# A convolution's LayerNorm statistics taken chunk by chunk, a fourth weight slot, and finer dependencies in one decoder layer

### What is the reference?

```python
def conformer_conv(u, hist, conv_w, conv_b, ln_g, ln_b, w_conv_out):
    a, gte = jnp.split(u, 2, axis=-1)
    z = a * jax.nn.sigmoid(gte)
    zc = jnp.concatenate([hist.astype(z.dtype), z], axis=1)
    y = lax.conv_general_dilated(zc, conv_w[:, None, :].astype(z.dtype), window_strides=(1,),
                                 padding='VALID', dimension_numbers=('NWC', 'WIO', 'NWC'),
                                 feature_group_count=D_CONV) + conv_b      # 31 taps, depthwise
    y = layer_norm(y, ln_g, ln_b)
    y = y * jax.nn.sigmoid(y)
    return y @ w_conv_out, zc[:, zc.shape[1] - (CONV_K - 1):]

def decoder_layer(x, p, attn_fn, conv_hist, ...):
    h = rms_norm(x, norm_mix_pre)
    q, k, v, u, gates = jnp.split(h @ w_in, IN_SPLITS, axis=-1)
    ...
    o, kv_bufs = attn_fn(q, k, v)
    a = o.reshape(B, T, ATTN_OUT_W).astype(x.dtype) @ w_attn_out
    c, conv_tail = conformer_conv(u, conv_hist, conv_w, conv_b, conv_ln_g, conv_ln_b, w_conv_out)
    g = jax.nn.sigmoid(gates).reshape(B, T, 2, D_MODEL)
    mix = (g[:, :, 0] * a + g[:, :, 1] * c) @ w_out
    x = x + rms_norm(mix, norm_mix_post)
    h2 = rms_norm(x, norm_ffn_pre)
    gg, uu = jnp.split(h2 @ w_ffn_in, 2, axis=-1)
    f = (jax.nn.silu(gg) * uu) @ w_ffn_out
    x = x + rms_norm(f, norm_ffn_post)
    x = x + jax.nn.sigmoid(rms_norm(x, ple_norm) @ w_ple_gate) * (p @ w_ple_proj)
    return x, kv_bufs, conv_tail
```

### Which lines change?

- The third buffers of `xin` and `hbb` are given up once the attention is over, and the weight ring grows from three slots to four.
- The LayerNorm statistics of a 512-row tile are no longer two long ScalarE passes over all 8 chunks and 16 matmuls after the convolution: each chunk is copied and squared by ScalarE as it leaves PSUM, and its two sums are accumulated by matmuls issued behind the next chunk's convolution. Keys of `ybuf` and `sT` are per chunk.
- The sample's convolution work at t = 0 stands ahead of the tile's convolution.
- The merge's matmuls are two operations: three products that don't need the convolution, then the one that does.
- `aT` is three buffers, and the SwiGLU output projection is three operations for each block of rows, each waiting for its own third of w_ffn_out.

```diff
-        add_wslot()
+        xin.pop().free(); hbb.pop().free()
+        add_wslot(); add_wslot()
...
-                i = rot("xin", 3)
+                i = rot("xin", len(xin))
...
-            ybuf = B("ybuf", [8, 512], F32)
-            sT = B("sT", [8, 512], BF16)
-            diag = [B("diag%d" % i, [31, 128], BF16) for i in range(2)]
-            zTs = B("zTs", [8, 542], BF16)
-            for kc in range(8):
-                P.add("dve", lambda e, kc=kc: e.tensor_copy(out=zTs.ap[:, kc, 0:541], in_=zT.ap[:, kc, 1:542]),
-                      reads=[zT.k(kc, "m"), zT.k(kc, "h")], writes=[zTs.k(kc)])
-            for kc in range(8):
-                dg = diag[kc % 2]
-                for i in range(31):
-                    P.add("dve", lambda e, dg=dg, i=i, kc=kc: e.tensor_scalar(out=dg.ap[:, i, :], in0=ident, scalar1=wT.ap[:, kc, i:i + 1], scalar2=None, op0=ALU.mult),
-                          reads=[cst.k("i"), wT.k()], writes=[dg.k(i)])
-                bank = rot("cbank", 2)
-
-                def fc(e, dg=dg, kc=kc, bank=bank):
-                    r = None
-                    for i in range(31):
-                        src = zT.ap[:, kc, i:i + 512] if i % 2 == 0 else zTs.ap[:, kc, i - 1:i - 1 + 512]
-                        r = e.matmul(out=ps(bank), lhsT=dg.ap[:, i, :], rhs=src, start=(i == 0), stop=(i == 30))
-                    return r
-                P.add("pe", fc, reads=[dg.k(i) for i in range(31)] + [zT.k(kc, "m"), zT.k(kc, "h"), zTs.k(kc)], writes=psk(bank))
-                P.add("act", lambda e, kc=kc, bank=bank: e.activation(out=ybuf.ap[:, kc, :], in_=ps(bank), func=AF.Identity, bias=vcol.ap[:, 0, kc:kc + 1], scale=1.0),
-                      reads=[vcol.k()], writes=psk(bank) + [ybuf.k()])
-                if t < 3:
-                    P.add("dve", lambda e, kc=kc: e.tensor_copy(out=zT.ap[:, kc, 0:30], in_=zT.ap[:, kc, 512:542]),
-                          reads=[zT.k(kc, "m")], writes=[zT.k(kc, "h")])
-            for dg in diag:
-                dg.free()
-            zTs.free()
-            ln_silu(ybuf.ap, [ybuf.k()], 512, sT.ap, [sT.k()], "p")
-            ybuf.free()
             if wsamp:
...
+            ybuf = B("ybuf", [8, 512], F32)
+            sT = B("sT", [8, 512], BF16)
+            diag = [B("diag%d" % i, [31, 128], BF16) for i in range(2)]
+            ybfr = [B("ybf%d" % i, [512], BF16) for i in range(3)]
+            ysqr = [B("ysq%d" % i, [512], BF16) for i in range(3)]
+            zTs = B("zTs", [8, 542], BF16)
+            for kc in range(8):
+                P.add("dve", lambda e, kc=kc: e.tensor_copy(out=zTs.ap[:, kc, 0:541], in_=zT.ap[:, kc, 1:542]),
+                      reads=[zT.k(kc, "m"), zT.k(kc, "h")], writes=[zTs.k(kc)])
+
+            def conv_a(kc):
+                dg = diag[kc % 2]
+                for i in range(31):
+                    P.add("dve", lambda e, i=i: e.tensor_scalar(out=dg.ap[:, i, :], in0=ident, scalar1=wT.ap[:, kc, i:i + 1], scalar2=None, op0=ALU.mult),
+                          reads=[cst.k("i"), wT.k()], writes=[dg.k(i)])
+                bank = rot("cbank", 2)
+
+                def fc(e):
+                    r = None
+                    for i in range(31):
+                        src = zT.ap[:, kc, i:i + 512] if i % 2 == 0 else zTs.ap[:, kc, i - 1:i - 1 + 512]
+                        r = e.matmul(out=ps(bank), lhsT=dg.ap[:, i, :], rhs=src, start=(i == 0), stop=(i == 30))
+                    return r
+                P.add("pe", fc, reads=[dg.k(i) for i in range(31)] + [zT.k(kc, "m"), zT.k(kc, "h"), zTs.k(kc)], writes=psk(bank))
+                P.add("act", lambda e: e.activation(out=ybuf.ap[:, kc, :], in_=ps(bank), func=AF.Identity, bias=vcol.ap[:, 0, kc:kc + 1], scale=1.0),
+                      reads=[vcol.k()], writes=psk(bank) + [ybuf.k(kc)])
+                ybf = ybfr[kc % 3]; ysq = ysqr[kc % 3]
+                P.add("act", lambda e: e.activation(out=ybf.ap, in_=ybuf.ap[:, kc, :], func=AF.Copy), reads=[ybuf.k(kc)], writes=[ybf.k()])
+                P.add("act", lambda e: e.activation(out=ysq.ap, in_=ybuf.ap[:, kc, :], func=AF.Square), reads=[ybuf.k(kc)], writes=[ysq.k()])
+                if t < 3:
+                    P.add("dve", lambda e: e.tensor_copy(out=zT.ap[:, kc, 0:30], in_=zT.ap[:, kc, 512:542]),
+                          reads=[zT.k(kc, "m")], writes=[zT.k(kc, "h")])
+
+            def conv_b(kc):
+                ybf = ybfr[kc % 3]; ysq = ysqr[kc % 3]
+
+                def fst(e):
+                    e.matmul(out=ps(2), lhsT=ones_bf, rhs=ybf.ap, start=(kc == 0), stop=(kc == 7))
+                    return e.matmul(out=ps(3), lhsT=ones_bf, rhs=ysq.ap, start=(kc == 0), stop=(kc == 7))
+                P.add("pe", fst, reads=[ybf.k(), ysq.k(), cst.k("o")], writes=psk(2, 3))
+
+            for kc in range(9):
+                if kc < 8:
+                    conv_a(kc)
+                if kc > 0:
+                    conv_b(kc - 1)
+            for dg in diag:
+                dg.free()
+            zTs.free()
+            ybk = [ybuf.k(kc) for kc in range(8)]
+            stt = B("stt", [3, 512], F32)
+            mean = stt.ap[:, 0, :]; var = stt.ap[:, 1, :]; rstd = stt.ap[:, 2, :]
+            P.add("act", lambda e: e.activation(out=mean, in_=ps(2), func=AF.Copy, scale=1.0 / D), reads=[], writes=psk(2) + [stt.k(0)])
+            P.add("dve", lambda e: e.tensor_tensor(out=var, in0=mean, in1=mean, op=ALU.mult), reads=[stt.k(0)], writes=[stt.k(1)])
+            P.add("dve", lambda e: e.scalar_tensor_tensor(out=var, in0=ps(3), scalar=1.0 / D, in1=var, op0=ALU.mult, op1=ALU.subtract),
+                  reads=[], writes=psk(3) + [stt.k(1)])
+            P.add("act", lambda e: e.activation(out=var, in_=var, func=AF.Sqrt, bias=epsb.ap[:, 0:1], scale=1.0), reads=[epsb.k()], writes=[stt.k(1)])
+            P.add("dve", lambda e: e.reciprocal(out=rstd, in_=var), reads=[stt.k(1)], writes=[stt.k(2)])
+            for kc in range(8):
+                P.add("dve", lambda e, kc=kc: e.tensor_tensor(out=ybuf.ap[:, kc, :], in0=ybuf.ap[:, kc, :], in1=mean, op=ALU.subtract), reads=[stt.k(0)], writes=[ybuf.k(kc)])
+                P.add("dve", lambda e, kc=kc: e.tensor_tensor(out=ybuf.ap[:, kc, :], in0=ybuf.ap[:, kc, :], in1=rstd, op=ALU.mult), reads=[stt.k(2)], writes=[ybuf.k(kc)])
+                P.add("act", lambda e, kc=kc: e.activation(out=sT.ap[:, kc, :], in_=ybuf.ap[:, kc, :], func=AF.Silu, bias=vcol.ap[:, 2, kc:kc + 1], scale=vcol.ap[:, 1, kc:kc + 1]),
+                      reads=[ybuf.k(kc), vcol.k()], writes=[sT.k(kc)])
+            sT_all = [sT.k(kc) for kc in range(8)]
+            ybuf.free(); stt.free()
+            for b_ in ybfr + ysqr:
+                b_.free()
...
-                        def fm(e, n=n, j=j, j4=j4, o_src=o_src, s_src=s_src, h_src=h_src, wga=wga, wgb=wgb):
+                        def fm1(e, n=n, j=j, j4=j4, o_src=o_src, h_src=h_src, wga=wga, wgb=wgb):
                             r = None
                             for k in range(2):
                                 e.matmul(out=ps(4, n), lhsT=w_ao.ap[:, k, 128 * j:128 * j + 128], rhs=o_src(k), start=(k == 0), stop=(k == 1))
-                            for k in range(8):
-                                e.matmul(out=ps(5, n), lhsT=w_co.ap[:, k, 128 * j:128 * j + 128], rhs=s_src(k), start=(k == 0), stop=(k == 7))
                             for k in range(8):
                                 e.matmul(out=ps(6, n), lhsT=wga.ap[:, k, 128 * j4:128 * j4 + 128], rhs=h_src(k), start=(k == 0), stop=(k == 7))
                             for k in range(8):
                                 r = e.matmul(out=ps(7, n), lhsT=wgb.ap[:, k, 128 * j4:128 * j4 + 128], rhs=h_src(k), start=(k == 0), stop=(k == 7))
                             return r
-                        P.add("pe", fm, reads=[w_ao.k(), w_co.k(), wga.k(), wgb.k()] + rk, writes=psk(4, 5, 6, 7))
+
+                        def fm2(e, n=n, j=j, s_src=s_src):
+                            r = None
+                            for k in range(8):
+                                r = e.matmul(out=ps(5, n), lhsT=w_co.ap[:, k, 128 * j:128 * j + 128], rhs=s_src(k), start=(k == 0), stop=(k == 7))
+                            return r
+                        P.add("pe", fm1, reads=[w_ao.k(), wga.k(), wgb.k()] + rk1, writes=psk(4, 6, 7))
+                        P.add("pe", fm2, reads=[w_co.k()] + rk2, writes=psk(5))
...
-                            rk = [oT.k(), sT.k()] + hkeys
+                            rk1 = [oT.k()] + hkeys
+                            rk2 = sT_all
...
-            aT = B("aT", [NFF, 512], BF16)
+            aTp = [B("aT%d" % i_, [8 if i_ < 2 else 6, 512], BF16) for i_ in range(3)]
...
-                def f(e, M=M, banks=banks, lhs=lhs):
-                    r = None
-                    for hf in range(2):
-                        for k in range(NFF):
```

(77 more changed lines are left out.)

### What did one profiled run look like?

The page is one execution under the profiler, slowest core; times in us unless marked ns, Lnnn a source line. Parts: engine busy times, 40 slices in busy tenths (PEclk is TensorE's granted clock), DMA queues, the critical chain, the costliest instruction groups (busy, mean ns, idle before and its releaser), DMA issues.

```text
span 3243.1 us, 28323 instructions; the slowest of 8 cores (3181.7 to 3243.1 us)
## 1 busy us (share of the span) xinstructions
PE 1936.7 (60%) x9052; PEld 884.4 (27%) x9052; DVE 932.1 (29%) x2288; ACT 592.0 (18%) x1089; POOL 98.6 (3%) x118
## 2 busy tenths in 40 slices
PE   2597667834446626575476458646555825846775
PEld 1364333411113212232222123222122312312332
DVE  3324141363323332211233222123322102531312
ACT  4322121210001031211210212020112102120212
POOL 0000000000000000000000000000000000000000
PEclk9875757555558867798788779878777967977887
DMA  7519383662157010864680058577007745821952
GB/s 171 130 33 171 67 156 85 144 110 58 56 106 113 1 34 7 131 92 78 104 144 1 32 82 134 89 124 146 3 33 123 130 104 102 153 78 27 154 96 65
DMA packets 144793, 297.21 MB, mean 92 GB/s; under 512 B 8700, under 2 KB 98956, under 8 KB 143257
## 3 DMA queue, kind: packets, MB, share of 16 engines
q0 software_dynamic: 113920, 138.42, 29.1%
q1 hardware_dynamic: 30729, 157.00, 19.9%
HBM read 419.56 MB, written 104.13 MB: 161 GB/s over the span
## 4 chain that ended last, share of the span: by engine, by line
PE 51%; DVE 15%; DMA 15%; ACT 8%; issue 7%; another core or an unknown queue 2%; DVEq 1%; ACTq 0%; SPq 0%; POOL 0%; POOLq 0%
PE psum L981 8%; PE psum L1241 5%; PE psum L1199 5%; PE psum L1201 4%; PE psum L1101 4%; DVE arena L973 4%; PE psum L560 3%; PE psum L1062 3%; DMA arena<-w_ffn_out 2%; PE psum L636 2%; DMA arena<-w_out 2%; DMA arena<-w_ple_gate 2%; PE psum L1064 2%; PE psum L926 2%
## 5 line engine op out<-in xcount | busy, mean ns | idle before, releaser
L981 PE MATMUL psum<-arena 128*128 128x512 bf16 x992 | 265.3, 435 | 150.0 <-DVE arena L973 150.0
L1101 PE MATMUL psum<-arena 128*128 128x512 bf16 (+1 forms) x612 | 180.4, 464 | 172.7 <-DMA arena<-w_out 71.7
L1241 PE MATMUL psum<-arena 128*128 128x512 bf16 (+1 forms) x748 | 170.4, 392 | 141.0 <-DMA arena<-w_ffn_out 141.0
L1199 PE MATMUL psum<-arena 128*128 128x512 bf16 (+1 forms) x880 | 184.6, 351 | 49.8 <-DVE arena L1207 31.8
L981 PEld LDWEIGHTS psum<-arena 128*128 128x128 bf16 x992 | 106.0, 109 | 308.7 <-issue 223.8
L1201 PE MATMUL psum<-arena 128*128 128x512 bf16 (+1 forms) x880 | 179.1, 344 | 0.0
L429 PE MATMUL psum<-arena 128*128 128x128 bf16 (+1 forms) x570 | 61.0, 272 | 196.0 <-DVE arena L420 152.0
L973 DVE TENSOR_SCALAR arena<-arena 128x128 bf16<-128x128 bf16 x992 | 164.3, 248 | 12.7 <-PE psum L981 12.2
L560 PE MATMUL psum<-arena 128*128 128x512 bf16 (+1 forms) x480 | 132.0, 449 | 53.2 <-DVE arena L552 41.2
L1207 DVE TENSOR_TENSOR arena<-psum,arena 128x512 bf16<-128x512 f32 x110 | 62.7, 586 | 327.7 <-ACT arena L1206 327.7
L1101 PEld LDWEIGHTS psum<-arena 128*128 128x128 bf16 (+1 forms) x612 | 68.4, 115 | 275.5 <-issue 234.9
(11 more groups left out here) (162 smaller groups left out, 2598.9 us busy)
## 6 DMA issues: line engine op xcount, KB each, us to landing
arena<-w_ffn_in POOLq DMA_DIRECT2D x40, 1024.0 KB, 21.2
arena<-w_in POOLq DMA_DIRECT2D x32, 1024.0 KB, 33.6
kv2048s<-c SPq DMA_DIRECT2D x16, 2046.0 KB
arena<-xo SPq DMA_DIRECT2D x32, 512.0 KB, 6.0
arena<-w_ffn_out POOLq DMA_DIRECT2D x8, 2048.0 KB, 17.4
kv512s<-c SPq DMA_DIRECT2D x4, 4088.0 KB
arena<-c SPq DMA_DIRECT2D x48, 256.0 KB, 2.7
arena<-w_in POOLq DMA_DIRECT2D x6, 1536.0 KB, 16.9
```

What stands on the lines that cost most here:

```text
L981: r = e.matmul(out=ps(bank), lhsT=dg.ap[:, i, :], rhs=src, start=(i == 0), stop=(i == 30))
L1101: r = e.matmul(out=psum[0:M, 512 * banks[hf]:512 * banks[hf] + 512], lhsT=lhs_fn(k), rhs=wb.ap[:, k, 512 * hf:512 * hf + 512], start=(k == ...
L1199: e.matmul(out=ps(bg, n), lhsT=wf.ap[:, k, 0, 128 * j4:128 * j4 + 128], rhs=src(k), start=(k == 0), stop=(k == 7))
L1241: r = e.matmul(out=psum[0:M, 512 * banks[hf]:512 * banks[hf] + 512], lhsT=lhs(k), rhs=wfos[k // 8].ap[:, k % 8, 512 * hf:512 * hf + 512], ...
```

### How fast was the old version?

| | |
|---|---|
| median of 3 runs | 3217.98 us (3212.28 to 3291.99) |
| profiled execution, its own time | 3244.65 us |
| its span (slowest core, core 2) | 3243.1 us; the cores 3181.7 to 3243.1 |
| mean granted TensorE clock, by core | 0.750 to 0.767 |
| busy: PE, VectorE, ScalarE | 1936.7 us (60%), 932.1 (29%), 592.0 (18%) |
| share of the chain that ended last | PE 51%, DVE 15%, DMA 15%, ACT 8%, issue 7% |
| PE idle before the SwiGLU output projection (L1241) | 141.0 us, for the load of w_ffn_out |
| PE idle before the token projections (L1101) | 172.7 us, 71.7 of it for the load of w_out |
| PE idle before the convolution's matmuls (L981) | 150.0 us, for the diagonals (L973) |
| PE idle before the merge (L1060) | 175.8 us, 89.9 of it for the SiLU (L899) |

### Did it help?

The edit saved 10.8% of the run time.

| | before | after |
|---|---|---|
| median | 3213.11 us (10 runs) | 2865.39 us (9 runs) |
| ratio of after to before | | 0.8917, 95% interval 0.8897 to 0.8937 |
| span of the profiled execution, slowest core | 3243.1 us | 2865.9 us |
| mean granted TensorE clock, by core | 0.750 to 0.767 | 0.796 to 0.803 |
| PE busy, slowest core | 1936.7 us | 1842.6 us |

One label ahead of the prediction needs mending: the stretch from 1636 to 2180 us is t = 1, the second of the four tiles, not the third.

What follows compares the result with a forecast made beforehand. TensorE in the tile loop was taken as stopped by short chains and weight loads. Savings of 62 us a tile, 248 for four, plus some 20, make 268 us, giving 2950 us, between 2885 and 3045.

Steps and rivals of the forecast that it cites:

- the weight loads: Ring: w_out loaded early, later loads fill the DMA, w_ffn_out's wait shrinks only in part; together about 17 us a tile.
- the merge: Tile's merge, split in two operations: sigmoids and products run under other work, slow matmuls behind gaps go; 32 us a tile.
- the sample's groups and a warmer clock: Beyond the four tiles' sum: some 20 us more saved for the sample's merge groups and a warmer clock.
- The normalisation itself stays: Normalisation after the statistics in each tile: its about 28 us were claimed to stay.
- the w_ple_gate load: This load is hidden too, but TensorE then meets p's load and norms, about 17 us long; 5 us saved.
- shallower inputs: Fewer input buffers in the loop over tiles: they take back about 3 us.
- The statistics: Behind the last convolution chunk: chunk by chunk they fit TensorE's gaps, about 4 us stay; 11 us saved a tile.
- serial order: Convolution: order stays serial, since VectorE's copy of the last 30 columns still waits for each chunk's matmuls.
- The path to slower: Loads of x and p wait behind weight loads, 20 us or more per stage and tile; near 3300 us; slower 0.02.

### Why was the prediction too small?

The main cause of the 348 us (3213.1 to 2865.4): TensorE stands still less at stage borders and between the merge's chunks, and two parts of the change bring two thirds of it. A fourth weight slot brings 117 us (with what it needs to fit, alone on the kernel before: 3210.5 to 3093.2 us; taken out of the changed kernel it costs 117 us again, 2982.7), and splitting the merge's matmuls brings 116 us (put back as one operation the kernel took 2981.2 us). Each of these kernels was measured in a single run. Statistics chunk by chunk bring 10.8 us a tile, 45 to 68 us for the kernel (2911.4 and 2933.3 us with them put back), per-chunk keys in the normalisation 41 to 51 us, and a separate wait for each third of w_ffn_out 22 us.

The forecast was 268 us. What it missed is above all two things: the keys of the normalisation, which it gave nothing, and the weight loads, to which it gave 76 us and which brought 139. Smaller errors went the other way: the merge was forecast 12 us too high, and 20 us were added for the sample's groups and a warmer clock that no run shows as a gain of its own.

**"The normalisation itself stays" was the step that failed outright.** The forecast took the normalisation (about 28 us a tile) as unchanged and gave the changed keys nothing. They end a wait. With one key for the whole buffer, a VectorE subtraction on chunk k + 1 counted as a write to what ScalarE was still reading for chunk k, so the engines took turns, 2.62 us a chunk; now it is 1.40 us. With the single key put back and everything else kept, the stretch from reciprocal to last SiLU went from 12.0 back to 21.5 to 22.0 us in each tile, and the kernel took 2916.8 us, 41 to 51 us more. The idle times were in the trace of before: VectorE idled 2.41 us ahead of the second chunk's subtraction and 1.13 us ahead of each of the six after it, released by the SiLU, on chunks with no data in common.

**The weight loads were under-sized.** Forecast: w_out's load off the path, but the loads behind it fill the DMA, so both waits together give 17 us a tile, the w_ple_gate load 5 more, less 3 for shallower inputs: 76 us. The balance fits the second tile: with three slots in the changed kernel it lost 20.3 us, the next two 29.2 and 27.3. It went wrong in four ways. It was worked out on one tile and taken for all four. In the first tile the SwiGLU stage lasts 121 to 126 us because of the sample's groups (78 in the second tile), the loads keep up, and both waits go (18.1 and 29.1 us before, 0.5 and 1.6 after, small rests that are no waits for a load): three slots cost 40.5 us there. In the third tile part of the wait moved and did not go: the wait for w_ffn_out fell from 59.3 to 22.7 us, and the one for w_ffn_in rose from 14.3 to 31.4. It gave the split wait on the thirds of w_ffn_out no term of its own; put back to a single wait, the kernel took 2887.8 us, 22 more. The 5 us for w_ple_gate, read in the last tile, came in the last tile alone: from the last matmul of the SwiGLU's output projection to the tile's end it went from 67.7 to 60.9 us there, and from 77.5, 67.8 and 67.9 to 78.9, 68.0 and 68.9 us in the others. And the two-deep inputs cost at most about 1 us a stage: with three slots, as before, the output projection's stretch is 38.9 to 40.0 us in the last three tiles and the last stage's 47.5 to 50.1, against 38.8 to 38.9 and 47.9 to 50.5 in the kernel before. The fourth slot (117 us) and the split wait (22 us) together are 139 us, not 76.

**The merge was right in kind and size.** Forecast 32 us a tile, 128 in all; measured 31 to 33 in three tiles, 24 in the first, 116 for the kernel. The reasoning from pace held: 208 matmuls took 77 us before; after, 190 take 46 and the other 18 run under the normalisation. That the 45 us forecast for all 208 at full pace match is partly luck: the pace after is not full behind the first wait, which costs some 4 us, and the 18 moved matmuls give them back. The granted clock shows the second half of it. Window table, core 2 of each kernel (window, its us, busy and count of PE, PEld, DVE, ACT, POOL, then PEclk, DMA share, GB/s); before, the merge:

```profile
1826.00:1904.00 78.00, 59.17 (x208) 22.93 (x208) 13.87 (x21) 9.36 (x17) 0.00 (x0) 0.83 0.09 34
```

and after:

```profile
1677.00:1723.00 46.00, 44.96 (x190) 18.76 (x190) 15.34 (x23) 10.15 (x18) 0.00 (x0) 0.93 0.00 1
```

0.83 of full speed before, 0.93 after. The chain of waits of the kernel before, 1400 to 2100 us, at the first eight matmuls of three of the merge's chunks:

```profile
1827.28 3.41 PE psum L1062 x8
...
1839.28 3.31 PE psum L1062 x8
...
1868.74 1.73 PE psum L1062 x8
```

3.41 us for eight matmuls of 512 columns is the pace of 1.2 GHz, 1.73 that of 2.4 GHz; of the eight chunks seven took 2.77 to 3.41 us there and one 1.73. With the merge put back as one operation the slow ones came back, 2.88 and 3.19 us, in six chunks of eight on that core. In the Trainium skill, "TensorE: Matmul & The Clock Gate", section "HAM oscillation — how this bites in real kernels", a kernel is described in which a wait for DMA between groups of matmuls throttles TensorE again, so that the next group starts cold, every time. Here the wait is for VectorE's sum, 2.4 us long ahead of six of the eight chunks, and this trace agrees for seven chunks of eight: the fifth kept the full pace behind the same 2.4 us. Of the 31 to 33 us a tile, 18.1 were idle time in front of a chunk's first product; the rest is this slower pace and the first chunk's products, moved under the normalisation.

**The statistics were right in size, though the sum was not as written.** Forecast 11 us a tile, from two ScalarE passes and eight matmuls of 3.6 us each with about 4 us that stay; these add up to 10.8 us, which would leave 7. The stretch from the last convolution matmul to the last matmul of the statistics was 13.7 us in the second tile, and 3.0 of it stay. Measured 10.8 (21.5 to 10.7 us from the last convolution matmul to the reciprocal), and back at 21.5 with them put behind the convolution.

**The convolution kept its serial order, as forecast**: the wait for the diagonals is 150.0 us before and 148.6 after. Its matmul stretch is 3.1 to 4.4 us shorter in three tiles and 2.6 us longer in the last, where it lasts only 56 us, about the time of its own 248 matmuls at full pace (54 us, by 1.73 us for eight), and leaves the statistics' matmuls hardly a wait to hide in. Why it is shorter in the others was not settled.

**A faster clock throughout was not a cause of its own.** The mean clock rose from 0.750-0.767 to 0.796-0.803, but in the run with the single key it was still 0.790 to 0.797 while the kernel was over 40 us slower. It was 0.771 to 0.780 with the fourth slot alone and 0.785 to 0.789 with either the merge or the three slots put back: in these runs it is higher where there are fewer gaps, and no run changes it by itself. The first tile, which has the sample's groups, gained 90.7 us, the others 83.7 to 90.8; the groups' share of the forecast's extra 20 us does not show either, as the merge put back costs 24 us there and 31 to 33 elsewhere. A part of the change that the forecast gave no term took some 11 us back in that tile: the sample's convolution work took 12.7 us behind the tile's normalisation before, and lengthens the gap ahead of the tile's convolution by 23.5 us after.

**The path to slower did not come up.** Loads of x and p that wait behind weights would have shown in the output projection and the last stage: the first got 1.0 to 2.6 us shorter; the last got 1.1 to 3.1 us longer in three tiles and 1.7 shorter in the fourth.

### What carries over to other kernels?

Where the trace shows short, regular idle times between two engines that work on different chunks of one buffer, the dependency is on the buffer and not on the data: price a change of keys by the idle times it ends, also where it is made for another reason. Work out a load balance for each iteration that differs (here the one with the extra rows, and the one in which TensorE also waited for w_ffn_in), and give each part of the change its own term. A split that closes a gap ahead of matmuls saves the gap and the slow matmuls behind it: price it by matmul count times pace.

### What did the runs show of the hardware that was not expected?

Behind w_out, a tile loads 8.25 slabs of 2 MB up to the last of w_ffn_out, in either kernel. In the last tile after, where of the cache copies only the convolution's (1.9 MB) is issued in that time, they took 130 us from the first issue to the last landing on core 2 (2621.2 to 2751.5), 15.8 us a slab, with three of them issued at once; before, w_out took 16.6 us there. The deeper queue made one slab little faster; it kept the DMA busy. Window tables, columns as above, the SwiGLU's stretch at t = 1; the last two numbers are the DMA share and GB/s. Before:

```profile
1960.00:2039.00 79.00, 78.70 (x352) 35.01 (x352) 14.53 (x21) 13.91 (x23) 7.01 (x8) 0.97 0.82 136
```

After:

```profile
1761.00:1839.00 78.00, 78.00 (x352) 34.70 (x351) 14.53 (x21) 13.82 (x22) 6.07 (x7) 0.97 1.11 162
```

The share in the SwiGLU's stretch went from 0.82 to 1.11 (the view also prints shares above 1), and the rate from 136 to 162 GB/s. In both kernels a load waits there until TensorE has released a slot, but with four slots one more slab is on its way by then. That this is where the fourth slot gains behind the merge fits the numbers and was not tested by itself.
